# Gated linear attention on one output bank per product, with a TensorE wait between head pairs, against two banks and all heads side by side

## The chip, the cores and the metric

The kernel runs on one core of a Trainium2 chip. The number that counts is the device time of one execution, in microseconds (us); before the change it is 1069.15 us, the median of three runs (1068.89 to 1069.89).

## The reference, cut to what matters

Two residual layers over 1024 tokens of width 1024, in float32. The first layer projects the normalised input once and feeds two head groups: sparse softmax attention that keeps 256 keys per query (group A), and chunked gated linear attention (group B, "GLA" here). The second is a recurrent block. Only GLA is touched. It has 4 heads with keys of 64 and values of 128 numbers, and cuts the 1024 tokens into 16 chunks of 64:

```python
q_dec = qc * jnp.exp(G)
k_dec = kc * jnp.exp(-G)
k_tail = kc * jnp.exp(G_last - G)
A = jnp.einsum('bnihd,bnjhd->bnhij', q_dec, k_dec)
A = jnp.where(mask, A, 0.0)
o_intra = jnp.einsum('bnhij,bnjhv->bnihv', A, vc)
chunk_state = jnp.einsum('bnjhd,bnjhv->bnhdv', k_tail, vc)
decay = jnp.exp(G_last[:, :, 0])
def step(S, inp):
    d, u = inp
    return d[..., None] * S + u, S
...
o_inter = jnp.einsum('bnihd,bnhdv->bnihv', q_dec, S_prev)
return (o_intra + o_inter).reshape(b, s, h, dv)
```

Each head's output is then normalised over its 128 values and multiplied by a gate before the output projection.

## The kernel before, in words

Everything is written out by hand: each engine has its own instruction list, and semaphores are the only ties between them. Large products are split into a high and a low part (`hH`, `hL`, `wH`, `wL`) and done as three matmuls (lines 1586 to 1588, function `three`).

The stage around the change is the loop over `i` in 0 to 15 on TensorE (PE). Each turn does one half of a gate projection: 24 matmuls of 128x512 (`column_half`). Behind some of them it puts a piece of GLA for a tile `t` of 128 tokens (two chunks). `gla_at(t)` says where: `7*t//4+1` for the first piece, one turn later the second, three turns later (at most 15) the third. There are 8 tiles, so each piece comes 8 times:

- `gla_turn(t)`: two transposes (line 1731) that turn the keys, then four products of keys and queries, one per head, contracted over 64 rows (line 1736). Heads 0 and 2 lie on partitions 0 to 63, heads 1 and 3 on 64 to 127. They are issued in pairs, one from either half, into two PSUM banks (2 and 3).
- `gla_update(t)`: the new part of the state. Eight matmuls of 64 rows and 64 output columns (line 1746), four positions of the array at a time, into banks 6 and 7, 128 columns each.
- `gla_output(u)`: for each of two head pairs four 64x64 matmuls (queries with state, line 1764) and two 128x128 ones (masked products with values, line 1769), into banks 4 and 5.

The turned keys are written to the free half of bank 4, beside the output. So the output waits for ScalarE (ACT) to have copied the latest turned keys (`kn_ready`, copy on line 924), for ACT to have read the previous output (`o_out`), and for VectorE (DVE): the masked products (`att_ready`, line 1270) and the state (`st_ready`, line 1282).

DVE meanwhile works through a bisection that finds the 256th largest score of each query: the counts on line 1230, in groups of three. `beside(n)` puts `gla_step(t)` between them: one masked copy, then for each of the two chunks two multiply-adds over 128 partitions that advance the state; each chunk waits for the update (`u_full`), and from the fourth chunk on for an earlier output (`o_full`), since four state buffers go round.

ACT evicts the gate halves (lines 945, 948), converts weights (line 769), copies turned keys (924), and reads outputs (932, 935). Behind the loop PE computes the first two query and key projections (`pair_part`), ACT rounds them (line 968), DVE forms their low part (line 1357), and the softmax attention begins (line 1674).

## Time and profile before

| | |
|---|---|
| median of three runs | 1069.15 us (1068.89 to 1069.89) |
| profiled execution: its own time | 1069.15 us |
| profiled execution: span of the instructions | 1067.4 us |
| PE busy | 985.2 us, 92% |
| weight loads busy (overlap PE) | 800.3 us, 75% |
| DVE busy | 679.1 us, 64% |
| ACT busy | 458.8 us, 43% |
| GpSimd busy | 272.2 us, 25% |
| mean granted TensorE clock | 0.972 |

The profile is of one execution. Its own time lies 1.75 us above the span, which runs from the first to the last recorded instruction. Shares are averages over stages with different limits: the GLA pieces all lie between 294 and 405 us, and what they cost has to be read there.

One reading aid: a float32 matmul leaves two records in the trace (two passes, of a high and a low part of the operand), so "x8" on line 1736 stands for four matmuls. The matmuls of `three` leave one record each.

### The profile page before, as it was taken

Reading aid. Unit: us, or ns where it says so; the run is one execution under the profiler, and the core shown is the slowest. Engines: PE = TensorE matmul, PEld = TensorE weight load, DVE = VectorE, ACT = ScalarE, POOL = GpSimd, SP = SyncE. Lnnn points to the kernel's source line nnn. Section 1 sums busy time; section 2 is a strip of 40 time slices with the busy share of each in tenths; the row PEclk is TensorE's granted clock in tenths of the full one; section 3 lists DMA queues with packets and bytes.
Section 4 is the critical chain, followed back from the end, with each engine's and each line's share of the span. In section 5 each row is a group of like instructions: output and inputs, shape, how many; then the busy total and the mean of one; then the engine's idle time right before and its main releaser. Section 6 shows DMA issues by size and latency. Waiting matters only on the chain.

```text
span 1067.4 us, 14745 instructions
## 1 busy us (share of the span) xinstructions
PE 985.2 (92%) x5706; PEld 800.3 (75%) x5706; DVE 679.1 (64%) x1190; ACT 458.8 (43%) x780; POOL 272.2 (25%) x199
## 2 busy tenths in 40 slices
PE   4997789989999899689999877999999999999997
PEld 3885669968877677467777565888888888888885
DVE  5313769997969688973555462467358575789252
ACT  6323552244433324334454564344337272766121
POOL 1310203201233322313132285121232131306200
PEclk8998999989999999989999998999999999999999
DMA  8251101200132223101010244222221111012152
GB/s 252 63 72 44 41 1 41 60 20 21 39 90 80 80 89 119 41 25 31 25 53 18 100 168 142 113 81 98 75 64 51 48 42 58 20 39 99 60 197 80
DMA packets 71740, 75.83 MB, mean 71 GB/s; under 512 B 5065, under 2 KB 58361, under 8 KB 71673
## 3 DMA queue, kind: packets, MB, share of 16 engines
q1 hardware_dynamic: 70400, 73.30, 21.9%
q10 hardware_dynamic: 1272, 1.62, 1.3%
q8 instruction: 44, 0.72, 0.3%
q14 instruction: 24, 0.19, 0.1%
HBM read 58.13 MB, written 16.25 MB: 70 GB/s over the span
## 4 chain that ended last, share of the span: by engine, by line
PE 81%; DVE 8%; ACT 5%; issue 3%; POOL 1%; DMA 1%; ACTq 0%; DVEq 0%; SPq 0%; POOLq 0%
PE ps L1586 23%; PE ps L1588 22%; PE ps L1587 22%; PE ps L1833 3%; PE ps L1817 2%; PE ps L1674 2%; DVE prob L1369 1%; PE ps L1676 1%; PE ps L1675 1%; ACT relu L862 1%; PE ps L1769 1%; DVE rank L1332 1%; DVE rank L1331 1%; DMA small<-in_gate_b 1%; POOL score L693 1%
## 5 line engine op out<-in xcount | busy, mean ns | idle before, releaser
L1586 PE MATMUL ps<-hH,wH 128*128 128x512 f32 x384 | 158.1, 412 | 16.7 <-DVE qkL L1357 11.6
L1230 DVE TENSOR_SCALAR_CACHE_REDUCE junk<-score,cand 128x384 bf16<-128x384 f32 (+2 forms) x192 | 169.6, 942 | 1.2
L1588 PE MATMUL ps<-hH,wL 128*128 128x512 f32 x384 | 151.8, 395 | 0.0
L1587 PE MATMUL ps<-hL,wH 128*128 128x512 f32 x384 | 151.4, 394 | 0.0
L613 POOL TENSOR_TENSOR wL<-raw,wH 128x1024 fp32r<-128x1024 f32 x32 | 77.2, 2417 | 155.6 <-ACT wH L769 155.6
L1586 PEld LDWEIGHTS ps<-hH,wH 128*128 128x128 f32 x384 | 73.2, 191 | 36.2 <-issue 22.3
L1586 PE MATMUL ps<-h1H,w_slot_H 128*128 128x512 f32 x256 | 99.8, 390 | 0.0
L1588 PE MATMUL ps<-h1H,w_slot_L 128*128 128x512 f32 x256 | 99.6, 389 | 0.0
L1587 PE MATMUL ps<-h1L,w_slot_H 128*128 128x512 f32 x256 | 99.6, 389 | 0.0
L1588 PEld LDWEIGHTS ps<-hH,wL 128*128 128x128 f32 x384 | 73.0, 190 | 16.0
L1587 PEld LDWEIGHTS ps<-hL,wH 128*128 128x128 f32 x384 | 73.4, 191 | 13.0
L1586 PE MATMUL ps<-wH,hH 128*128 128x256 f32 x256 | 73.9, 289 | 0.0
L610 POOL TENSOR_TENSOR w_slot_L<-raw,w_slot_H 128x1024 fp32r<-128x1024 f32 x16 | 41.3, 2585 | 125.0 <-ACT w_slot_H L765 125.0
L1587 PE MATMUL ps<-wL,hH 128*128 128x256 f32 x256 | 72.9, 285 | 0.0
L1588 PE MATMUL ps<-wH,hL 128*128 128x256 f32 x256 | 72.7, 284 | 0.0
L974 ACT ACTIVATE prob<-prob,small 128x128 f32<-128x128 f32 (+7 forms) x64 | 49.7, 777 | 47.9 <-DVE small L1375 47.9
L985 ACT ACTIVATE pT<-ps 128x512 f32<-128x512 f32 (+3 forms) x96 | 41.9, 488 | 56.9 <-PE ps L1817 56.6
L1369 DVE CUSTOM_DVE_ANT_0 prob<-ps,score 128x384 f32<-128x384 f32 (+5 forms) x48 | 42.8, 891 | 31.0 <-POOL score L693 24.6
L693 POOL TENSOR_TENSOR score<-nearm,near 128x256 f32<-128x256 bf16 x48 | 31.8, 676 | 95.3 <-DVE small L1369 94.8
L1586 PEld LDWEIGHTS ps<-h1H,w_slot_H 128*128 128x128 f32 x256 | 48.1, 188 | 10.0 <-issue 0.2
L1587 PEld LDWEIGHTS ps<-h1L,w_slot_H 128*128 128x128 f32 x256 | 48.1, 188 | 10.0
L1588 PEld LDWEIGHTS ps<-h1H,w_slot_L 128*128 128x128 f32 x256 | 48.0, 188 | 9.9
(242 smaller groups left out, 2197.2 us busy)
## 6 DMA issues: line engine op xcount, KB each, us to landing
raw<-in_even_w_in SPq DMA_DIRECT2D x32, 512.0 KB, 4.0
xt<-in_x SPq DMA_DIRECT2D x16, 512.0 KB, 5.6
raw<-in_odd_w_in SPq DMA_DIRECT2D x16, 512.0 KB, 3.9
gate_d<-gst SPq DMA_DIRECT2D x16, 256.0 KB, 2.3
raw_row<-in_even_w_out SPq DMA_DIRECT2D x8, 512.0 KB, 3.5
x_d<-xt SPq DMA_DIRECT2D x8, 512.0 KB, 2.6
raw_row<-in_odd_w_out SPq DMA_DIRECT2D x8, 512.0 KB, 3.3
xt<-x_d SPq DMA_DIRECT2D x8, 512.0 KB, 5.0
```

The costliest lines, as they stand in the source:

```text
L610: pool.tensor_tensor(w_slot_L[s][:, :, :], raw[:, c % 2, :, :], w_slot_H[s][:, :, :].bitcast(F32), ALU.subtract).then_inc(w_lo, 1)
L613: pool.tensor_tensor(wL[:, s, :, :], raw[:, c % 2, :, :], wH[:, s, :, :].bitcast(F32), ALU.subtract).then_inc(w_lo, 1)
L693: pool.tensor_tensor(dst, nearm[:, qb, NEAR - w:NEAR], near[:, p % 2 * 2 + e, NEAR - w:NEAR], ALU.add).then_inc(near_ready, 1)
L974: act.activation(prob[:, i, 0:w], prob[:, i, 0:w], ACT.Exp, bias=nmx[:, c:c + 1], accum_out=lsum[:, c:c + 1]).then_inc(exp_done[e], 1)
L985: act.activation(pT[:, e, 0:m * P], ps[:, TURN_BANK[e], 0:m * P], ACT.Copy).then_inc(turn_out, 1)
L1230: return steps(dve.tensor_scalar(junk1[:, j % 3, 0:(qb + 1) * P], score_of(qb), threshold, None, op, ALU.add, accum_out=dst[:, j:j + 1]))
L1369: dve.tensor_tensor_reduce(out=prob[:, i, 0:w].rearrange("p (b w) -> p b w", b=banks), in0=ps[:, b:b + banks, 0:wb], in1=mask_of(qb).rearr ...
L1586: pe.matmul(dst, lH, rH, start=k == 0, stop=False)
L1587: pe.matmul(dst, lH, rL, start=False, stop=False)
L1588: return pe.matmul(dst, lL, rH, start=False, stop=k == nk - 1)
L1674: yield pe.matmul(ps[:, b + i, 0:wb], qh, kh[:, cols], start=True, stop=False)
L1833: both = [pe.matmul(ps[e * A_DIM:(e + 1) * A_DIM, 7, 0:P], v[:, kb, (2 * p + e) * A_DIM:(2 * p + e + 1) * A_DIM], pT[:, e, i * P:(i + 1) * ...
```

## The change

All products of a tile's four heads go to one bank: the key-query products to bank 3, the output of tile `u` to bank 4 or 5 in turn, and the turned keys to bank 2. Heads are computed in the order 0, 2, 1, 3, the two on the lower partitions first; behind the second, `own` makes PE wait until that matmul is complete before it begins on the upper partitions. The state update becomes four matmuls of 64 rows, 128 output columns and 256 columns of values, of which DVE uses the diagonal halves; DVE therefore updates each chunk in four multiply-adds over 64 partitions instead of two over 128. The semaphores follow: the output no longer waits for the copied keys, and only for the output before the previous one; the update counts by chunk.

```diff
         def keys_out(t):
             act.wait_ge(kn_full, t + 1)
             if t >= 2:
-                act.wait_ge(u_full, 4 * (t - 1))
-            act.activation(kn[:, t % 2, :, :], ps[:, O_BANK, NEAR:2 * NEAR].rearrange("p (a n) -> p a n", a=2), ACT.Copy).then_inc(kn_ready, 1)
+                act.wait_ge(u_full, 2 * (t - 1))
+            act.activation(kn[:, t % 2, :, :], ps[:, 2, 0:2 * P].rearrange("p (a n) -> p a n", a=2), ACT.Copy).then_inc(kn_ready, 1)
 
         def gla_result(u):
             act.wait_ge(o_full, u + 1)
+            b = 4 + u % 2
...
-            act.activation(g_st[:, u % 2, :].rearrange("p (j e n) -> p e j n", j=2, e=2),
-                           ps[:, O_BANK:O_BANK + 2, 0:NEAR].rearrange("p e (j n) -> p e j n", j=2), ACT.Copy)
+            act.activation(g_st[:, u % 2, :], ps[:, b, :], ACT.Copy)
...
         def gla_step(t):
             dve.wait_ge(gla_const, 4)
-            dve.wait_ge(att_full, 2 * (t + 1))
+            dve.wait_ge(att_full, t + 1)
...
-                dve.wait_ge(u_full, 4 * (t + 1))
+                dve.wait_ge(u_full, c + 1)
...
                 for pr in range(2):
-                    ins = dve.scalar_tensor_tensor(state[:, (c + 1) % 4, pr, :], state[:, c % 4, pr, :], decay[:, pr, c:c + 1],
-                                                   ps[:, 6 + c % 2, pr * B_VAL:(pr + 1) * B_VAL], ALU.mult, ALU.add)
+                    for e in range(2):
+                        rows = slice(64 * e, 64 * e + 64)
+                        ins = dve.scalar_tensor_tensor(state[rows, (c + 1) % 4, pr, :], state[rows, c % 4, pr, :],
+                                                       decay[rows, pr, c:c + 1],
+                                                       ps[rows, 6 + c % 2, pr * 2 * B_VAL + e * B_VAL:pr * 2 * B_VAL + (e + 1) * B_VAL],
+                                                       ALU.mult, ALU.add)
...
-            outputs = sum(gla_at(u)[2] < gla_at(t)[0] for u in range(NT))
-            if outputs:
-                pe.wait_ge(o_out, outputs)
             for pr in range(2):
-                last = pe.transpose(ps[:, O_BANK, NEAR + pr * P:NEAR + (pr + 1) * P], bqk[:, 2 + pr, toks], ident[:, :])
+                last = pe.transpose(ps[:, 2, pr * P:(pr + 1) * P], bqk[:, 2 + pr, toks], ident[:, :])
             last.then_inc(kn_full, 1)
             if t:
                 pe.wait_ge(att_ready, t)
-            for pr in range(2):
-                both = [pe.matmul(ps[:, ATT_BANK + e, pr * P:(pr + 1) * P], kdec[64 * e:64 * e + 64, pr, toks],
-                                  bqk[64 * e:64 * e + 64, pr, toks], start=True, stop=True) for e in range(2)]
-            for ins in both:
-                ins.then_inc(att_full, 1)
+            for h in (0, 2, 1, 3):
+                rows = slice(h % 2 * 64, h % 2 * 64 + 64)
+                last = pe.matmul(ps[:, 3, h * P:(h + 1) * P], kdec[rows, h // 2, toks], bqk[rows, h // 2, toks],
+                                 start=True, stop=True)
+                if h == 2:
+                    own(last)
+            last.then_inc(att_full, 1)
 
         def gla_update(t):
             pe.wait_ge(kn_ready, t + 1)
-            if t:
-                pe.wait_ge(st_ready, 2 * t)
-            for pr in range(2):
-                four = [pe.matmul(ps[64 * e:64 * e + 64, 6 + cc, pr * P:(pr + 1) * P],
-                                  kn[64 * cc:64 * cc + 64, t % 2, pr, 64 * e:64 * e + 64],
-                                  bv[64 * cc:64 * cc + 64, t, (2 * pr + e) * B_VAL:(2 * pr + e + 1) * B_VAL],
-                                  start=True, stop=True) for cc in range(2) for e in range(2)]
-            for ins in four:
-                ins.then_inc(u_full, 1)
+            for cc in range(2):
+                c = 2 * t + cc
+                if c >= 2:
+                    pe.wait_ge(st_ready, c - 1)
+                rows = slice(cc * CHUNK, (cc + 1) * CHUNK)
+                for pr in range(2):
+                    last = pe.matmul(ps[:, 6 + cc, pr * NEAR:(pr + 1) * NEAR], kn[rows, t % 2, pr, :],
+                                     bv[rows, t, pr * NEAR:(pr + 1) * NEAR], start=True, stop=True)
+                last.then_inc(u_full, 1)
 
         def gla_output(u):
             pe.wait_ge(att_ready, u + 1)
             pe.wait_ge(st_ready, 2 * u + 1)
-            pe.wait_ge(kn_ready, sum(gla_at(t)[0] <= gla_at(u)[2] for t in range(NT)))
-            if u:
-                pe.wait_ge(o_out, u)
-            for pr in range(2):
-                cols = slice(pr * B_VAL, (pr + 1) * B_VAL)
+            if u >= 2:
+                pe.wait_ge(o_out, u - 1)
+            for h in (0, 2, 1, 3):
+                cols = slice(h * B_VAL, (h + 1) * B_VAL)
+                rows = slice(h % 2 * 64, h % 2 * 64 + 64)
                 for cc in range(2):
                     c = 2 * u + cc
-                    for e in range(2):
-                        pe.matmul(ps[cc * CHUNK:(cc + 1) * CHUNK, O_BANK + e, cols],
-                                  bqk[64 * e:64 * e + 64, pr, c * CHUNK:(c + 1) * CHUNK],
-                                  state[64 * e:64 * e + 64, c % 4, pr, :], start=True, stop=False)
-                for e in range(2):
-                    h = 2 * pr + e
-                    last = pe.matmul(ps[:, O_BANK + e, cols], att[:, u % 2, h, :], bv[:, u, h * B_VAL:(h + 1) * B_VAL],
-                                     start=False, stop=True)
+                    out_rows = slice(cc * CHUNK, (cc + 1) * CHUNK)
+                    pe.matmul(ps[out_rows, 4 + u % 2, cols],
+                              bqk[rows, h // 2, c * CHUNK:(c + 1) * CHUNK], state[rows, c % 4, h // 2, :],
+                              start=True, stop=False)
+                last = pe.matmul(ps[:, 4 + u % 2, cols], att[:, u % 2, h, :], bv[:, u, cols], start=False, stop=True)
+                if h == 2:
+                    own(last)
             last.then_inc(o_full, 1)
```

In what order the instructions stand on TensorE, at turn 5 of the loop (update of tile 2, then output of tile 1), before. `kn` are the turned keys, `bv` the values, `bqk` the queries, `att` the masked products.

```order
L1746 MATMUL ps<-bv,kn 64x128 [waits st_ready,kn_ready]
L1746 MATMUL ps<-bv,kn 64x128 x7
L1764 MATMUL ps<-state,bqk 64x128 [waits kn_ready,o_out,st_ready,att_ready]
L1764 MATMUL ps<-state,bqk 64x128 x3
L1769 MATMUL ps<-bv,att 128x128 x2
L1764 MATMUL ps<-state,bqk 64x128 x4
L1769 MATMUL ps<-bv,att 128x128 x2
```

The same place after the change:

```order
L1750 MATMUL ps<-bv,kn 128x256 [waits st_ready,kn_ready]
L1750 MATMUL ps<-bv,kn 128x256
L1750 MATMUL ps<-bv,kn 128x256 [waits st_ready]
L1750 MATMUL ps<-bv,kn 128x256
L1765 MATMUL ps<-state,bqk 64x128 [waits st_ready,att_ready]
L1765 MATMUL ps<-state,bqk 64x128
L1768 MATMUL ps<-bv,att 128x128
L1765 MATMUL ps<-state,bqk 64x128 x2
L1768 MATMUL ps<-bv,att 128x128
L1765 MATMUL ps<-state,bqk 64x128 [waits pe_step]
L1765 MATMUL ps<-state,bqk 64x128
L1768 MATMUL ps<-bv,att 128x128
```

The eight small updates have become four wide ones, the two runs of 64x64 work and 128x128 work have become four of each (the fourth follows below the piece), and the output has lost the waits for the copied keys and the last output and gained one for its own step in the middle.

On TensorE at turn 4 (first piece of tile 2, then output of tile 0), before:

```order
L1731 MATMUL ps<-ident,bqk 128x128 [waits kn_ready]
L1731 MATMUL ps<-ident,bqk 128x128
L1736 MATMUL ps<-bqk,kdec 128x128 [waits att_ready]
L1736 MATMUL ps<-bqk,kdec 128x128 x3
L1764 MATMUL ps<-state,bqk 64x128 [waits kn_ready,st_ready,att_ready]
L1764 MATMUL ps<-state,bqk 64x128 x3
```

The same place after the change:

```order
L1730 MATMUL ps<-ident,bqk 128x128 [waits kn_ready]
L1730 MATMUL ps<-ident,bqk 128x128
L1736 MATMUL ps<-bqk,kdec 128x128 [waits att_ready]
L1736 MATMUL ps<-bqk,kdec 128x128
L1736 MATMUL ps<-bqk,kdec 128x128 [waits pe_step]
L1736 MATMUL ps<-bqk,kdec 128x128
L1765 MATMUL ps<-state,bqk 64x128 [waits st_ready,att_ready]
```

Here the output stood right behind the transposes and waited for the copy of what they had just turned; now it does not, and the four key-query products are cut in two by the wait for PE's own step.

## Rows read from the trace of the kernel before

**Rows 1.** The page's chain that ended last, shares by engine.

```profile
PE 81%; DVE 8%; ACT 5%; issue 3%; POOL 1%; DMA 1%; ACTq 0%; DVEq 0%; SPq 0%; POOLq 0%
```

**Rows 2.** Timeline, 414 to 418 us: start, us, engine, what, count, idle before and releaser.

```profile
415.07 0.17 DVE L1325 TENSOR_SCALAR need<-cnt 128x6 f32<-128x6 f32 x1
415.15 0.58 ACT L968 ACTIVATE qkH<-ps 128x512 fp32r<-128x512 f32 x1
415.85 0.69 DVE L1357 SCALAR_TENSOR_TENSOR qkL<-ps,qkH 128x512 fp32r<-128x512 f32 x1 [0.60 <-ACT qkH L968]
415.95 0.39 PE L1588 MATMUL ps<-hH,wL 128*128 128x512 f32 x1
416.38 0.60 ACT L968 ACTIVATE qkH<-ps 128x512 fp32r<-128x512 f32 x1 [0.64 <-PE ps L1588]
```

**Rows 3.** Waits, 286 to 416.4 us: who waited for whom; total us, times, longest.

```profile
DVE state L1282 <- PE ps L1769: 16.5, 4, 7.8
ACT g_st L932 <- DMA gla_d<-g_st: 14.9, 3, 6.5
DVE state L1282 <- PE ps L1746: 7.9, 4, 5.1
PE ps L1764 <- ACT kn L924: 3.5, 3, 1.7
```

**Rows 4.** Timeline of PE at turn 5, update and output.

```profile
323.84 0.67 PE L1746 MATMUL ps<-bv,kn 64*64 64x128 f32 x16
324.32 0.40 PE L1764 MATMUL ps<-state,bqk 64*64 64x128 f32 x8
324.65 0.71 PE L1769 MATMUL ps<-bv,att 128*128 128x128 f32 x4
325.29 0.45 PE L1764 MATMUL ps<-state,bqk 64*64 64x128 f32 x8
325.67 0.71 PE L1769 MATMUL ps<-bv,att 128*128 128x128 f32 x4
326.14 0.48 PE L1586 MATMUL ps<-hH,wH 128*128 128x512 f32 x1
```

**Rows 5.** The same, of a stretch that holds only the first three of line 1769's records.

```profile
324.65 0.60 PE L1769 MATMUL ps<-bv,att 128*128 128x128 f32 x3
```

**Rows 6.** Timeline of PE at turn 6, products of keys and queries.

```profile
331.99 0.71 PE L1736 MATMUL ps<-bqk,kdec 64*128 64x128 f32 x8
332.64 0.50 PE L1586 MATMUL ps<-hH,wH 128*128 128x512 f32 x1
```

**Rows 7.** Timeline at turn 4, ACT's key copy and what waits for it.

```profile
315.79 0.39 ACT L924 ACTIVATE kn<-ps 128x256 f32<-128x256 f32 x1
316.29 0.24 PEld L1764 LDWEIGHTS ps<-state,bqk 64*64 64x64 f32 x8 [0.84 <-issue]
```

**Rows 8.** Timeline of PE at turn 3, an update alone.

```profile
308.44 0.67 PE L1746 MATMUL ps<-bv,kn 64*64 64x128 f32 x16
309.04 0.50 PE L1586 MATMUL ps<-hH,wH 128*128 128x512 f32 x1
```

**Rows 9.** Timeline at turn 11, first piece and output.

```profile
371.88 0.51 PE L1764 MATMUL ps<-state,bqk 64*64 64x128 f32 x8 [1.73 <-ACT kn L924]
374.98 0.74 PE L1586 MATMUL ps<-hH,wH 128*128 128x512 f32 x1
```

**Rows 10.** Windows: stretch, its us, busy us of PE, PEld, DVE, ACT, POOL, granted clock, DMA, GB/s.

```profile
371.90:375.00 3.10, 3.10 (x25) 2.31 (x25) 0.00 (x0) 0.00 (x0) 2.16 (x1) 0.54 0.76 196
376.00:410.00 34.00, 34.00 (x229) 26.90 (x228) 32.80 (x82) 10.76 (x37) 9.86 (x6) 1.00 0.25 75
```

**Rows 11.** Timeline of DVE, state updates of tiles 2 and 7.

```profile
328.53 1.30 DVE L1282 SCALAR_TENSOR_TENSOR state<-state,small,ps 128x128 f32<-128x128 f32 x4
396.18 0.61 DVE L1282 SCALAR_TENSOR_TENSOR state<-state,small,ps 128x128 f32<-128x128 f32 x2 [0.56 <-PE ps L1746]
```

**Rows 12.** Timeline of PE, the last update's start.

```profile
395.36 0.67 PE L1746 MATMUL ps<-bv,kn 64*64 64x128 f32 x16
```

More of the change, by code:

```diff
@@ L375, in evictions @@
         return conv, i + 1 - conv
-    ATT_BANK, O_BANK = 2, 4
     S_BANK = [2, 4]
@@ L931, in gla_result @@
                 act.wait_ge(gla_out[u % 2], 16 * (u // 2))
-            act.activation(g_st[:, u % 2, :].rearrange("p (j e n) -> p e j n", j=2, e=2),
-                           ps[:, O_BANK:O_BANK + 2, 0:NEAR].rearrange("p e (j n) -> p e j n", j=2), ACT.Copy)
+            act.activation(g_st[:, u % 2, :], ps[:, b, :], ACT.Copy)
             for h in range(B_HEADS):
-                ins = act.activation(gjunk[:, h, :], ps[:, O_BANK + h % 2, h // 2 * B_VAL:(h // 2 + 1) * B_VAL], ACT.Square,
+                ins = act.activation(gjunk[:, h, :], ps[:, b, h * B_VAL:(h + 1) * B_VAL], ACT.Square,
                                      accum_out=gssq[:, u * B_HEADS + h:u * B_HEADS + h + 1])
@@ L1266, in gla_step @@
             dve.wait_ge(gla_const, 4)
-            dve.wait_ge(att_full, 2 * (t + 1))
+            dve.wait_ge(att_full, t + 1)
             if t >= 2:
                 dve.wait_ge(o_full, t - 1)
-            dve.copy_predicated(att[:, t % 2, :, :].rearrange("p (j e) n -> p e j n", j=2),
-                                tri[:, :].unsqueeze(1).unsqueeze(1).to_broadcast([P, 2, 2, P]),
-                                ps[:, ATT_BANK:ATT_BANK + 2, 0:NEAR].rearrange("p e (j n) -> p e j n", j=2)).then_inc(att_ready, 1)
+            dve.copy_predicated(att[:, t % 2, :, :], tri[:, :].unsqueeze(1).to_broadcast([P, B_HEADS, P]),
+                                ps[:, 3, :].rearrange("p (h n) -> p h n", h=B_HEADS)).then_inc(att_ready, 1)
             for c in (2 * t, 2 * t + 1):
```

## The prediction, as it was put on record

> **What bounds the kernel now.** I began with the page's chain that ended last. Its shares by engine give PE 81% and DVE 8% [rows 1], so time added to PE counts unless it lies where another engine ends last. The GLA pieces lie between 294 and 405 us, so the second view is the timeline just behind them, where the stage hands over. DVE ends its bisection with the small instruction at 415.07, then sits idle 0.60 us for ACT's rounding of the first query projection; ACT itself waits 0.64 us for PE before it can round the second, at 416.38 [rows 2]. So PE ends this stage last, and the others are ready about a microsecond before. What PE loses in the GLA pieces moves everything behind by as much. The third view is the waits of the stage. DVE waited 24.4 us in 8 waits for PE (16.5 for an output, 7.9 for an update), which is slack; PE waited in 3 places for ACT's key copy, 3.5 us in all, which is loss [rows 3]. ACT's 14.9 us for the store of earlier results matter only through its rounding at 415.15, which ends at 415.73, 0.6 us ahead of PE's last matmul of that stage [rows 2, 3].
>
> **How a piece is priced.** The timeline of turn 5 shows the GLA work as blocks of one array shape [rows 4]. A float32 matmul is two passes. Three passes of line 1769 last 0.60 us and four 0.71 us [rows 4, 5], so a further pass of 128 columns costs 0.11 us. The block of four begins at 324.65 and the next shape at 325.29, so 0.64 us: 0.31 us for one pass with filling and emptying, and 3 times 0.11. When the same shape follows (325.67 to 326.14) it is 0.47, so a change of shape costs 0.17 to 0.20 us. Emptying is bounded by the last pass's own length: 0.71 less 0.44 between the first and last start is 0.27, and 0.20 of that is seen before the next block starts (0.64 less 0.44).
>
> **Key-query products, 8 times.** Before: 8 passes in pairs from 331.99 to 332.64, 0.65 us [rows 6], about what 4 serial passes of line 1769 take (0.64). So a pair costs what one costs. After: two matmuls on the same rows, 4 serial passes, their last start 0.44 us into the block; then PE must see its own completion: 0.27 us of the last pass and the time from a signal to a weight load. That has one row: the key copy ends at 315.79 + 0.39 = 316.18 and the load starts at 316.29, 0.11 us [rows 7]. Then a second block of 0.64. Sum 0.44 + 0.38 + 0.64 = 1.46, which is 0.81 more than before, times 8: 6.5 us. Bounds: without any signal time 5.6, with 0.22 instead of 0.11 7.4.
>
> **State update, 8 times.** Before, four positions at once: 0.60 us when a projection follows (308.44 to 309.04) [rows 8], 0.48 when the output follows with the same 64x64 shape (323.84 to 324.32) [rows 4]; four of either kind is 4.3 us. After: four matmuls of 256 columns, 8 passes of 0.22 us (twice 0.11). No row shows two matmuls on one half of the rows followed by two on the other, so I bound it. If the two chunks run fully side by side, 4 passes: 0.10 + 3 x 0.22 = 0.76 to the last start, and 0.31 to empty, 1.07 us. If nothing overlaps, 8 passes: 0.10 + 7 x 0.22 + 0.31 = 1.95 us. Between them: matmuls start in the order in which they stand, so that the third can start with the second but not before it; then three matmul lengths count (3 x 0.44) and the block is 1.50. I take that, since in rows 4 and 6 everything that overlaps stands next to each other. 8 x 1.50 is 12.0; in turns 2 and 9 the update follows the key-query block of the same shape and saves 0.3 each. 11.4 less 4.3 is 7.1 us; bounds 3.7 and 10.7.
>
> The Trainium skill (TensorE: Matmul & The Clock Gate, "Part 3: Packing small matmuls") says that matmuls keep their order in start and end, and that only weight loads are pulled ahead. By that rule the middle case, 1.50 us, holds; the 16 records in 0.67 us that rows 4 show agree, as neighbours in that list have different positions. They don't exclude the other ends.
>
> **Output, 8 times.** Before: 324.32 to 326.14, 1.82 us, 1.85 when a shape change stands ahead [rows 4]. After: per head one block of two 64x64 matmuls on the same rows but different output halves, then one 128x128 matmul. Before, four 64x64 matmuls including such pairs took 0.38 us (325.29 to 325.67), so two take about 0.37. The 128x128 matmul has 2 passes: 0.31 + 0.11 = 0.42. Four heads: 4 x 0.79 = 3.16, less 0.17 as the projection behind has the last shape. The own wait replaces 0.20 of emptying by 0.38: plus 0.18. Sum 3.17, 1.33 more than before, times 8: 10.6 us. What is new here is mostly the number of shape changes: four a tile before, eight now. Bounds: 9.7 without any signal time; 13.1 if two 64x64 matmuls cost as much as a 128x128 one (4 x 0.05) and the signal takes twice 0.11.
>
> The Trainium skill (TensorEngine Tiling (Array Packing), "Tiling Modes") states that changing the tiling mode drains the engine, and (same page, "Restrictions and Gotchas") that row tiles may not use one PSUM bank at the same time, which software must see to. The 0.17 to 0.20 us at each change of shape in rows 4 agree with the first. Without a price for the four more changes a tile (8 x 4 x 0.18 = 5.8 us) the sum would end at 1082.5 us.
>
> **What goes.** The three waits for the key copy: 3.5 us by rows 3 and a little more by weight loads, since the output no longer stands behind it. At turn 11 the last of them is followed by an output at the lower clock (granted 0.54 from 371.9 to 375.0 [rows 10]): 371.88 to 374.98 is 3.10 us instead of 1.85 [rows 9], and the projection behind begins slowly too, some 0.25. Without the idle 1.73 us ahead I expect that stretch at full clock: 1.5 us. Together 5.0 us.
>
> **DVE.** The 15 chunk updates of two multiply-adds each become 15 of four. Four in a row take 1.30 us and two 0.61 [rows 11], so the cost per instruction is about 0.31, and I take the same for 64 partitions, as each still runs over 128 columns: 15 chunks x 2 more x 0.31 = 9.3 us. It fits in 24.4 us of waits. The tightest place is the end: PE goes from the last update (395.36 [rows 12]) to its last matmul (415.95 + 0.39) in 21.0 us, and gains 1.0 for the update and two outputs of 1.33, 24.6 us. DVE has from 396.18 to 415.24 19.1 us, starts about 1.0 later and has 0.6 more for the one chunk update left: 20.7 of 24.6. What covers DVE's extra work is PE's own slowness; if it were gone, DVE would end the stage, up to 3 us later than PE.
>
> ACT reads one bank instead of two with as many elements: nothing. The looser waits on `o_out` and `st_ready` ended no idle time of PE: nothing.
>
> **Sum.** 6.5 + 7.1 + 10.6 - 5.0 = 19.2 us on PE, all ahead of 416 us where PE ends last. The profiled execution took 1069.15 us (span 1067.4 and 1.75 around it), which is also the median, so 1069.15 + 19.2 = 1088.3 us. With the low ends 5.6 + 3.7 + 9.7 - 5.0 it is 1083.2; with the high ends 7.4 + 10.7 + 13.1 - 5.0 it is 1095.4.
>
> **The rivals.**
> - *Chunks of the update fully side by side.* For it: rows 4 show four positions busy at once. Against: there they are neighbours. It takes 8 x 0.43 = 3.4 us off: 1084.9 us.
> - *The low clock comes back.* The pieces now hold more gaps, and turns 4, 9 and 11 join two or three of them. For it: the one low stretch of this stage stands behind a piece with a gap [rows 9, 10]. Against: turn 5's piece, which also stops at each shape, ran as fast as the others. At 3.10 against 1.85 us a piece of 3.2 us grows by 2.1; three such are 6.4: 1094.7 us.
> - *DVE ends the stage.* Its waits for outputs are longer now, and each of its steps is later by 0.6 to 1.2 us. Against: the sum above. 1091 us.
> - *Not slower, on the other side.* PE's passes on the same rows could follow each other so closely that a pair costs what it did side by side, as would be if the paired passes of line 1736 were in truth already serial. Then only the 16 own waits are left, 16 x 0.18 = 2.9 us, against 5.0 saved: 1067.1 us. It decides where a block of 4 passes costs under half of a block of 8. Against: 8 paired passes last 0.71 us, the same as 4 single ones [rows 4, 6].
>
> **Chances.** The forecast with its middle case 0.50, the side-by-side update 0.18, the low clock 0.15, DVE 0.10, not slower 0.03, and 0.04 for still more than that. Predicted 1088.3 us; the range 1081.5 to 1095.5 reaches over the first four. About 0.2% (2 us) is what a measurement here tells from no change. Faster by over 0.2% 0.01, within it 0.02, slower 0.97.
>
> **What would show it.** In the changed profile: key-query blocks of about 1.46 us with a break in the middle, updates of 1.5, outputs of about 3.2; no wait of PE for the key copy; clock 1.0 at turn 11; DVE still idle ahead of line 1357's first instruction, and PE's last matmul ahead of the attention at about 435 us. The forecast is wrong if the update block is near 1.07 or 1.95, if a granted clock near 0.5 shows between 300 and 430 us, or if DVE's line 1357 starts with no idle time ahead of it. A total that fits while the three blocks do not would also count against it.

## The result and the profile after

After the change the kernel takes 1088.59 us (median of 4 runs, 1086.76 to 1089.56), against 1069.3 us (1068.89 to 1069.89) for the one before on the same chip: 1.0175 times as long, 95% interval 1.0157 to 1.0192. A second set of the same two gave 1.015 (1.0132 to 1.0168). The forecast was 1088.3 us. The total fits; the steps under it fit less well.

| | before | after |
|---|---|---|
| profiled execution, own time | 1069.15 | 1089.96 |
| its span | 1067.4 | 1088.2 |
| PE, weight loads, DVE, ACT busy | 985.2, 800.3, 679.1, 458.8 | 1011.9, 817.2, 696.0, 458.8 |
| mean granted TensorE clock | 0.972 | 0.964 |
| ahead of the first key transposes | 294.7 | 297.1 |
| from there to the first softmax matmul ("the stage") | 123.2 | 139.4 |
| all behind that | 649.6 | 651.7 |

The last three rows come from the timeline of PE: the first transposes start at 294.68 and 297.09 us, the first softmax matmul at 417.84 and 436.53. The change touches only the stage, and that grew by 16.3 us. The other 4.5 us of this pair of profiles lie where both kernels issue the same instructions. In a second profile of the changed kernel the part ahead was 294.6 us, the stage 139.5 and the rest 650.5, so what lies outside the stage came out 3.6 us shorter there. I therefore take 16.3 us as the price of the change. It rests on one profile of before and two of after, each with one low-clock stretch (a stretch in which TensorE is granted about half its clock) in the stage, worth some 1.5 us.

The page of the changed kernel, busy times and the shares by engine of the chain that ended last:

```profile
PE 1011.9 (93%) x5642; PEld 817.2 (75%) x5642; DVE 696.0 (64%) x1220; ACT 458.8 (42%) x780; POOL 272.1 (25%) x199
PE 82%; DVE 8%; ACT 5%; issue 3%; POOL 1%; DMA 1%; DVEq 0%; SPq 0%; POOLq 0%; ACTq 0%
```

PE is still the bound [rows 1], with 64 records fewer and 26.7 us more of busy time. The timeline of PE at turn 5, the place of rows 4 (start, us, engine, what, count):

```profile
329.76 1.14 PE L1750 MATMUL ps<-bv,kn 64*128 64x256 f32 x8
330.83 0.44 PE L1765 MATMUL ps<-state,bqk 64*64 64x128 f32 x4
331.20 0.49 PE L1768 MATMUL ps<-bv,att 128*128 128x128 f32 x2
331.62 0.43 PE L1765 MATMUL ps<-state,bqk 64*64 64x128 f32 x4
331.98 0.49 PE L1768 MATMUL ps<-bv,att 128*128 128x128 f32 x2
332.53 0.44 PE L1765 MATMUL ps<-state,bqk 64*64 64x128 f32 x4
...
333.92 0.47 PE L1588 MATMUL ps<-hH,wH 128*128 128x512 f32 x1
```

Read the starts. (What the two records of a float32 matmul hold is shown by no run; only their number and their lengths are used.) The update takes 1.07 us (329.76 to 330.83; before 0.48), the output 3.09 us (330.83 to 333.92; before 1.82) [rows 4]. A 128x128 matmul has its next shape 0.42 us behind its start, except in the middle, where PE waits for its own step: 331.98 to 332.53 is 0.55. And the key-query products at turn 6, the place of rows 6:

```profile
339.80 1.48 PE L1736 MATMUL ps<-bqk,kdec 64*128 64x128 f32 x8
341.21 0.50 PE L1588 MATMUL ps<-hH,wH 128*128 128x512 f32 x1
```

1.41 us instead of 0.65. The waits from 286 to 435 us (who waited for whom; total us, times, longest):

```profile
DVE state L1282 <- PE ps L1768: 12.7, 3, 6.0
DVE state L1282 <- PE ps L1750: 9.6, 2, 6.4
PEld ps L1736 <- PE ps L1736: 2.0, 8, 0.2
PEld ps L1765 <- PE ps L1768: 2.0, 8, 0.2
```

The three waits of PE for the key copy [rows 3] are gone. New are PE's own: 8 and 8, some 0.2 us each for the weight load. DVE's waits for PE hardly fell (24.4 to 22.3 us), although DVE had more to do, as PE's pieces were later too.

### The profile page after: what moved, and what is told of

The parts are those of the page before. It is cut to its first block, busy times and chain, and to the rows that moved or that the text cites. A ratio compares the mean times of both kernels' runs of the same rounds, so it can differ in the third digit from the quotient of the medians.

```text
span 1088.2 us, 14635 instructions
## 1 busy us (share of the span) xinstructions
PE 1011.9 (93%) x5642; PEld 817.2 (75%) x5642; DVE 696.0 (64%) x1220; ACT 458.8 (42%) x780; POOL 272.1 (25%) x199
## 4 chain that ended last, share of the span: by engine, by line
PE 82%; DVE 8%; ACT 5%; issue 3%; POOL 1%; DMA 1%; DVEq 0%; SPq 0%; POOLq 0%; ACTq 0%
PE ps L1588 23%; PE ps L1589 22%; PE ps L1590 22%; PE ps L1833 3%; PE ps L1817 2%; PE ps L1676 2%; DVE prob L1371 1%; PE ps L1768 1%; PE ps L1678 1%; PE ps L1765 1%; PE ps L1677 1%; ACT relu L861 1%; PE ps L1736 1%; DVE rank L1334 1%; DVE rank L1333 1%
## 5 line engine op out<-in xcount | busy, mean ns | idle before, releaser
L1588 PE MATMUL ps<-hH,wH 128*128 128x512 f32 x384 | 159.7, 416 | 16.5 <-DVE qkL L1359 10.9
L1218 DVE SCALAR_TENSOR_TENSOR score<-relu,wq,score 128x384 f32<-128x384 f32 (+5 forms) x42 | 42.1, 1002 | 21.5 <-ACT relu L861 18.0
```

The source lines that it names most:

```text
L1218: dve.scalar_tensor_tensor(score_of(qb), relu[:, n % 2, 0:w], wq[:, qb, h:h + 1], score_of(qb), ALU.mult, ALU.add).then_inc(acc_done, 1)
L1588: pe.matmul(dst, lH, rH, start=k == 0, stop=False)
```

## The experiments

"The stage" is the stretch of the table above, taken from one profile each, so a difference below about 1.5 us between two of them says little. By estimate a stretch of 3.4 us with a granted clock of 0.56 costs 3.4 x 0.44 = 1.5 us. It falls at other places in other kernels, so it is given where it matters. The runs of before that stood beside the experiments had medians of 1069.6 to 1071.0 us. The last digits of line numbers differ between kernels.

### The changed kernel with the update as before

```diff
         def gla_update(t):
-            for cc in range(2):
...
-                for pr in range(2):
-                    last = pe.matmul(ps[:, 6 + cc, pr * NEAR:(pr + 1) * NEAR], kn[rows, t % 2, pr, :],
-                                     bv[rows, t, pr * NEAR:(pr + 1) * NEAR], start=True, stop=True)
+            for pr in range(2):
+                four = [pe.matmul(ps[64 * e:64 * e + 64, 6 + cc, pr * P:(pr + 1) * P],
...
```

DVE's chunk update is again two multiply-adds over 128 partitions.

> The changed kernel with one part undone: the state update is again eight matmuls of 64x64 with 128 columns, all four positions in turn, and the vector engine again updates a chunk in two multiply-adds. Theory A (in the changed profile the wide update block lasts 1.07 us, both chunks side by side): before an output the block goes back to about 0.5 us plus one shape change, before a projection to 0.60; over 8 tiles PE's stage from the first transposes to the first softmax product gets 3.5 to 4 us shorter, from 139.4 to about 135.7 us, and the time is 0.3% below the changed kernel. Theory B (the sum on record, a wide block of 1.50): 7.1 us shorter, about 132.3 us.

Measured: 1081.8 us (1080.95 to 1082.96), 1.0097 of before (1.008 to 1.0114). The stage is 136.86 us, with one more low-clock stretch than the changed kernel has; less 1.5 for that it is 135.4, 4.1 below 139.45. The update is back at 0.48 and 0.60 us. DVE's part was changed back as well, but here as in the changed kernel PE ends the stage. So the wide update costs about 4 us, which is 8 x 1.07 less 4.3 and what two joined pieces save (below), and not the 7.1 of the forecast.

### Before, with the key-query products of one row half first

```diff
-            for pr in range(2):
-                both = [pe.matmul(ps[:, ATT_BANK + e, pr * P:(pr + 1) * P], kdec[64 * e:64 * e + 64, pr, toks],
-                                  bqk[64 * e:64 * e + 64, pr, toks], start=True, stop=True) for e in range(2)]
+            both = []
+            for e in range(2):
+                for pr in range(2):
+                    last = pe.matmul(ps[:, ATT_BANK + e, pr * P:(pr + 1) * P], kdec[64 * e:64 * e + 64, pr, toks],
+                                     bqk[64 * e:64 * e + 64, pr, toks], start=True, stop=True)
+                both.append(last)
```

Two banks stay, and no wait is added.

> The kernel before, only the order of the four key-query products changed: both on the lower 64 rows first, then both on the upper, still into two banks and with no wait between. Theory A (each half of the rows takes its own matmuls as they come, however they are ordered): the block stays at 0.65 us, the time within 0.1% of before. Theory B (matmuls start in the order in which they stand, so only neighbours overlap): three matmul lengths instead of two, 0.65 + 0.22 = 0.87 us, 8 times: 1.7 us slower. Theory C (no overlap except between neighbours' single passes): about 1.0 us a block, 3 us slower.

Measured: 1070.17 us (1069.35 to 1071.42), 0.9995 of before (0.9985 to 1.0004). The timeline of PE, the products at turn 6:

```profile
333.96 0.72 PE L1738 MATMUL ps<-bqk,kdec 64*128 64x128 f32 x8
334.61 0.50 PE L1586 MATMUL ps<-hH,wH 128*128 128x512 f32 x1
```

0.65 us, the same as paired [rows 6]. Each half of the rows works through its own matmuls; that two matmuls for the lower half stand together ahead of two for the upper half costs nothing. The forecast's middle case for the update would have made it 0.87 us. (The stage was 121.7 us, 1.4 less than before, because the low-clock stretch of turn 11 did not come in this execution.) So the order alone is not what makes the changed block 0.76 us longer. What is left is the wait for PE's own step, which keeps the two halves from writing into the one bank at the same time. One bank without the wait was not run.

### The changed kernel with three own waits instead of one

```diff
-                if h == 2:
+                if h != 3:
                     own(last)
```

At both places, so 32 more waits.

> The changed kernel with PE waiting for its own step behind each of the first three heads instead of the second alone, in the key-query products and in the output: 2 + 2 more waits a tile, 32 in all. Theory A (a wait costs the last pass's end and the signal, about 0.3 us where the shape stays, and only 0.13 us where the shape changes anyway): key-query block 1.40 + 2 x about 0.32 = 2.05 us, output 3.09 + 2 x 0.13 = 3.35 us, over 8 tiles 7.2 us slower than the changed kernel, about 1095.8 us. Theory B (a wait costs the same at either place, 0.3 us): output 3.7 us, 10 us slower.

Measured: 1096.83 us (1093.88 to 1099.34), 1.0242 (1.0214 to 1.0269). The stage is 147.85 us, 8.4 more, of which 1.5 is one more low-clock stretch. The products at turn 6:

```profile
344.88 2.11 PE L1736 MATMUL ps<-bqk,kdec 64*128 64x128 f32 x8
346.93 0.50 PE L1588 MATMUL ps<-hH,wH 128*128 128x512 f32 x1
```

2.05 us, so two more waits cost 0.64, 0.32 each. Here the four matmuls already followed one another. The first wait costs 0.76, so by this measure 0.44 of it is the overlap of the two halves that it ends. The output went from 335.67 to 339.02, 3.35 instead of 3.09: two more waits cost 0.26, 0.13 each. An own wait costs more where the shape stays than where it changes. That fits a change of shape costing 0.17 to 0.20 us by itself [rows 4], as if the engine emptied there anyway. 8 x 0.64 + 8 x 0.26 = 7.2, seen 6.9.

### Before, with the output head by head

```diff
-            for pr in range(2):
+            for h in (0, 2, 1, 3):
+                pr, e = divmod(h, 2)
...
-                    for e in range(2):
-                        pe.matmul(ps[cc * CHUNK:(cc + 1) * CHUNK, O_BANK + e, cols],
+                    pe.matmul(ps[cc * CHUNK:(cc + 1) * CHUNK, O_BANK + e, cols],
...
```

Two banks, no own wait: this takes only the order of the changed kernel's output.

> The kernel before, only the output changed: head by head in the order 0, 2, 1, 3 (two 64x64 matmuls, then one 128x128), still into two banks, without PE's wait for itself and with all waits of before. It separates the price of the shape changes from that of the wait. Theory A (the output's extra 1.27 us a tile in the changed kernel is mostly eight shape blocks for four): output block about 2.96 us against 1.83, 8 x 1.13 = 9 us slower than before. Theory B (it is mostly the own wait and the one bank): block near 2.2 us, 3 us slower.

Measured: 1081.65 us (1077.79 to 1082.3), 1.0087 (1.0062 to 1.0111); stage 135.08, 11.9 more, about 3 of it from two more low-clock stretches. PE at turn 5, first and last of the output:

```profile
327.00 0.39 PE L1764 MATMUL ps<-state,bqk 64*64 64x128 f32 x4
...
329.66 0.49 PE L1767 MATMUL ps<-bv,att 128*128 128x128 f32 x2
329.91 0.47 PE L1586 MATMUL ps<-hH,wH 128*128 128x512 f32 x1
```

2.91 us instead of 1.82, with the same matmuls. Of the 1.27 us that the changed output costs, the order makes 1.09: four more changes of shape, and the heads' matmuls one after the other instead of side by side. These two are not separated here; at 0.17 to 0.20 us a change the former would be 0.7 to 0.8. The remaining 0.18 us go with the own wait and the single bank.

### Before, with like shapes of the output together

```diff
+            inside(0)
+            from_state(0)
+            from_state(1)
+            for t in range(NT):
+                if gla_at(t)[1] == gla_at(u)[2]:
+                    gla_update(t)
+            last = inside(1)
```

`inside` are the 128x128 matmuls of a pair, `from_state` the 64x64 ones; the update of the same turn stands between.

> The kernel before with the output's matmuls in another order, all results the same: first the two 128x128 products of the first head pair, then all eight 64x64 ones, the next tile's state update (64x64 too) where there is one, and last the two 128x128 ones of the second pair. Shape changes of a turn with update and output fall from 4 to 2, in the others from 4 to 2 or 3. Theory A (a shape change costs 0.17 to 0.20 us on PE, whatever stands around it): 14 changes less, 2.6 us faster. Theory B (the cost is in emptying between dependent blocks): no change beyond 0.1%.

Measured: 1068.59 us (1067.07 to 1072.32), 0.9977 (0.9966 to 0.9989). PE at turn 5:

```profile
326.07 0.60 PE L1770 MATMUL ps<-bv,att 128*128 128x128 f32 x4
326.60 0.67 PE L1763 MATMUL ps<-state,bqk 64*64 64x128 f32 x16
327.09 0.62 PE L1746 MATMUL ps<-bv,kn 64*64 64x128 f32 x16
327.63 0.71 PE L1770 MATMUL ps<-bv,att 128*128 128x128 f32 x4
328.10 0.47 PE L1586 MATMUL ps<-hH,wH 128*128 128x512 f32 x1
```

2.03 us for update and output, 2.30 before (323.84 to 326.14) [rows 4]: 0.27 us less with two changes of shape less. It is the opposite of the change, and it gains: 2.4 us against the 1070.99 us of before beside it, where 2.6 were expected. The stage went from 123.16 to 123.02 only, but with twice the time at the low clock (6.8 against 3.4 us), and the profiled execution was the longest of the set (1072.32 us).

### Before, with the key copy ahead of the gate on ScalarE

```diff
+            for t in range(NT):
+                if i == gla_at(t)[0]:
+                    keys_out(t)
...
-            for t in range(NT):
-                if i == gla_at(t)[0]:
-                    keys_out(t)
```

This asks what the removed waits are worth by themselves.

> The kernel before with one thing moved on the scalar engine: the copy of the turned keys stands right behind the copy of the gate half, ahead of the sigmoid and of the weight conversion. Nothing on TensorE changes. It takes the wait away that the changed kernel lost with its banks. Theory A (the three waits for the key copy, 0.72, 1.25 and 1.77 us, and the low clock behind the last, 1.5 us, are what the change gained): PE's stage from the first transposes to the first softmax product goes from 123.2 to about 118 us, the time to about 1064. Theory B (the low clock comes whatever the wait does, as it did in the changed kernel at the same turn): 3.7 us, about 1065.6.

Measured: 1070.9 us (1068.93 to 1073.27), 0.9999 (0.9989 to 1.001). Both theories missed: no gain, and a stage of 121.8 us. The timeline at the end of the stage:

```profile
415.05 0.17 DVE L1325 TENSOR_SCALAR need<-cnt 128x6 f32<-128x6 f32 x1
415.26 1.29 DVE L1357 SCALAR_TENSOR_TENSOR qkL<-ps,qkH 128x512 fp32r<-128x512 f32 x2
416.69 0.58 PE L1674 MATMUL ps<-qkH 64*128 64x256 f32 x2 [4.96 <-DVE qkL L1357]
```

PE left its last output at 400.56 us instead of 405.16 and was done with the projections at 411.7; then it waited 4.96 us for DVE, whose last bisection step stands at 415.05, as before (415.07) [rows 2]. DVE had waited 5.3 us less for PE (19.1 instead of 24.4) and had been busy 5.3 us more, with the same instructions. Nearly all of that lies in two small instructions on six numbers a partition: lines 1237 and 1239 took 12.4 us together in this stage, against 7.2 before. Why is the subject of the last experiment.

### Both of these together, and the changed kernel again

> The early key copy and the grouped shapes together, on the kernel before: a version meant to beat both. By the sums of the two, 3.7 to 5.2 and 2.6 us: 1061.5 to 1063 us.

Measured: 1069.88 us (1068.91 to 1074.0), 0.9996 (0.9983 to 1.0008). The stage is 120.39 us, PE waits 5.3 us for DVE, whose last bisection step `need` comes at 414.38: the same bound. The 1061.5 to 1063 us expected were missed, as the two gains were added up on TensorE alone.

> The changed kernel once more, unchanged, for the part of the difference that lies outside the stage. In the first pair of profiles the stage from the first transposes to the first softmax product grew by 16.3 us (123.2 to 139.4), what stands ahead of it by 2.4 and what stands behind by 2.1, with the same instructions. Theory A (those 4.5 us are where the low-clock stretches fall in one execution, not the change): the stage again grows by 16 to 16.5 us, the rest by another amount, from -2 to +5. Theory B (the change costs them too): again +2.4 and +2.1 within 0.3.

Measured: 1087.45 us (1085.77 to 1088.46), 1.015 (1.0132 to 1.0168), stage 139.46, which is again 16.3 us more. The part ahead is as long as before (294.6 us) and the part behind 0.9 us longer, not 2.4 and 2.1 us: theory A for the stage. The low-clock stretch stands at turn 4 in this execution (320.5 to 324.5 us) and turn 11's output runs at full clock, in 3.09 us.

### DVE's steps one place later

```diff
-                if n == 34 + 3 * t:
+                if n == 35 + 3 * t:
```

Here `n` numbers the bisection's groups of three counts. Each `gla_step` comes one group later, so that DVE waits less for PE. First with the early key copy alone, then with the output's new order too.

> The early key copy on the kernel before, and the vector engine's GLA steps one group of counts later (at n = 35 + 3t instead of 34 + 3t), so that it waits less for TensorE. The early copy alone took PE's waits away (PE left the last output at 400.56 instead of 405.16 us) but won nothing, and its vector engine ended the bisection at 415.05 us as before. Theory A (the vector engine, with its 24 us of waits for TensorE, was within a microsecond of ending the stage, and took over): now it ends near 412 and the stage falls from 121.8 to about 118.5 us, the time by 3 to 4 us against before, to about 1067 where before is 1071. Theory B (the time lies elsewhere, in ACT or in the low clock): no more than 1 us.

> Early key copy, grouped shapes and the later steps of the vector engine together. Theory A: the stage falls by a further 2 us against the version without grouped shapes, to about 116.5 us; the time is 5.5 to 7 us below before, ratio 0.994. Theory B (the vector engine still ends the stage): stage at 119 to 120 us, ratio 0.997 to 1.

Measured: 1069.87 us (1069.07 to 1070.78), 0.9998 (0.9989 to 1.0008), stage 121.58; and 1067.94 us (1065.58 to 1069.88), 0.9975 (0.9966 to 0.9984), stage 119.82. Both fell short. DVE no longer ends the stage (at its end PE waits only the 1.5 us of before), but PE now waits for DVE early on. PE at turn 4 in the second:

```profile
320.48 0.72 PE L1736 MATMUL ps<-bqk,kdec 64*128 64x128 f32 x8 [1.88 <-DVE att L1270]
```

In both profiles the wait is followed by a low-clock stretch of 3.4 us. So the next kernel puts the step of tile 1 back to its place:

> All three edits as in the version before, only the vector engine's step for tile 1 stands at its old place (n = 37). There TensorE had waited 1.9 us for the masked copy of tile 1 (at turn 4), followed by a low-clock stretch. Theory A (that wait and its low clock, about 3.5 us, stood between the version and its gain; then the vector engine ends the stage at about 118 us after its start): stage from 119.8 to 117.5 to 118.5 us, time 3.5 to 5 us below before, ratio 0.9955 to 0.997. Theory B (the vector engine gets as much later as TensorE gets earlier): stage stays at 119.8, ratio 0.9975.

Measured: 1064.58 us (5 runs, 1063.53 to 1067.5), 0.9955 of before (0.9939 to 0.9971), stage 116.55 us, no low clock in it. This version beats both kernels: by 0.45% the one before. Its timeline at the stage's end:

```profile
409.06 0.17 DVE L1325 TENSOR_SCALAR need<-cnt 128x6 f32<-128x6 f32 x1
411.04 1.42 DVE L1357 SCALAR_TENSOR_TENSOR qkL<-ps,qkH 128x512 fp32r<-128x512 f32 x2 [1.81 <-ACT qkH L968]
412.60 0.39 PE L1674 MATMUL ps<-qkH 64*128 64x256 f32 x2 [1.50 <-DVE qkL L1357]
```

DVE is done 1.8 us before it is needed, and PE waits only 1.50 us, as it did at this place before the change.

### What ate DVE's time: GpSimd at an eighth of its products

The kernel with the early key copy again, with DVE and GpSimd side by side:

```profile
387.03 2.38 POOL L613 TENSOR_TENSOR wL<-raw,wH 128x1024 fp32r<-128x1024 f32 x1
387.13 2.31 DVE L1239 SCALAR_TENSOR_TENSOR cand<-cand,rej 128x6 int32<-128x6 int32 x1
...
400.36 1.14 DVE L1230 TENSOR_SCALAR_CACHE_REDUCE junk<-score,cand 128x896 bf16<-128x896 f32 x1
401.21 2.40 POOL L613 TENSOR_TENSOR wL<-raw,wH 128x1024 fp32r<-128x1024 f32 x1
401.55 2.09 DVE L1237 TENSOR_SCALAR rej<-cnt 128x6 int32<-128x6 f32 x1
```

An instruction on six numbers a partition, 0.17 us alone, took 2.31 and 2.09 us, and ended 0.03 us after GpSimd's. The count on line 1230, whose end also lies beside GpSimd, kept the 1.14 us that it has elsewhere. The Trainium skill (SBUF — State Buffer, "Who interferes with whom") says that a DVE instruction with two SBUF inputs contends with a GpSimd instruction that reads SBUF, as does one in a two-port mode, which `tensor_scalar` can enter except in the form that writes out its accumulator; in such a mode whoever issues first keeps the shared port pair for the whole instruction and the other fully blocks. These rows agree: the two that were held began 0.10 and 0.34 us after GpSimd's, and the count, which has an accumulator, was not held. That the ports are the cause is the explanation of the Trainium skill; the experiment below tests only whether GpSimd's products are.

```diff
-                pool.tensor_tensor(gst[:, hf, :], gst[:, hf, :], g_sig[:, :], ALU.mult).then_inc(silu_done, 1)
+                pool.tensor_tensor(gst[:, hf, 0:16], gst[:, hf, 0:16], g_sig[:, 0:16], ALU.mult).then_inc(silu_done, 1)
```

The low part of the weights, too, is formed on 16 of each 128 columns only. The rest of both results is left out, so this kernel's output is not the reference's; it serves the timing alone.

> This is the kernel before with the key copies put ahead of the sigmoids (as in e4_keys_early), in which GpSimd does only an eighth of two of its products in this stage: the low part of the weights (line 613, 8 of its 9 in this stage) and the gate multiplication (line 673, 16 times). The rest of both results is left out, so the output is not the reference's. In e4_keys_early DVE's small instructions on lines 1237 and 1239, which take 0.17 us alone, took up to 2.3 us wherever a GpSimd product ran, and ended within 0.04 us of its end; together they took 12.4 us instead of 4.6. Theory L (GpSimd's products hold these DVE instructions, and this ate what the earlier key copy had saved): no instruction of these two lines takes over 0.5 us; after DVE's last wait for an output (about 376 us in e4) it loses 5.1 us less, so DVE's instruction need comes at about 410.5 instead of 415.05 us, PE waits under 2 us instead of 4.96 for DVE behind the stage, its first softmax matmul is at 413 to 414 instead of 416.69 us, and the time is about 3 us below e4_keys_early, 0.997 of before. Theory M (something else lengthens them, or DVE is bound by its own work and its waits for PE): need stays at 414 to 415 us, the softmax starts at 416.5, ratio 1.000.

Measured: 1066.14 us (1063.8 to 1066.4), 0.9965 of before (0.9952 to 0.9977), where the same kernel with GpSimd's full work had 0.9999. None of the 27 instructions took over 0.18 us. The timeline at the end:

```profile
409.31 0.17 DVE L1329 TENSOR_SCALAR need<-cnt 128x6 f32<-128x6 f32 x1
...
413.15 0.39 PE L1678 MATMUL ps<-qkH 64*128 64x256 f32 x2 [1.51 <-DVE qkL L1361]
```

`need` came 5.7 us earlier (expected: some 4.5), the wait is 1.51 instead of 4.96, the softmax starts at 413.15 instead of 416.69. Theory L holds: with GpSimd's products short, the earlier copy's gain on PE reaches the end of the stage. In the kernel with the copy and GpSimd's full work it had been eaten by DVE's small instructions beside GpSimd's. The cut removes all holding, also the 2.6 us of it (7.2 less 4.6) that the kernel before has, and may bring ScalarE forward too; before with short products but without the earlier copy was not run, so the 3.5 us are not all the copy's. The holding is also part of what made the version above quicker: its DVE lines 1237 and 1239 took 8.8 us together, against 12.5 in the one with the copy and the slots.

## Why the prediction was right, and where not

- **Direction and bound: right.** PE ended the stage before and ends it after; what its pieces gained in length came out at the end: 16.3 us.
- **Key-query products: right.** 1.46 us predicted, 1.41 measured; 8 x 0.76 is 6.1 of the 6.5 predicted. The kernel that changes only the order shows that this costs nothing. The one with more waits gives 0.32 us for a wait, where 0.38 was summed, and the overlap that the first wait ends makes the other 0.44.
- **State update: the term was mis-sized, and this is the step that failed.** The forecast took 1.50 us, on the ground that matmuls start in the order in which they stand, so that two matmuls for one half of the rows hold up those for the other half. Measured is 1.07 us, the forecast's lower bound to the hundredth (the two chunks fully side by side), which gives 3.9 instead of 7.1 us: 8 x 1.07 is 8.6, less 4.3 for the old updates, less 0.2 at each of turns 2 and 9. The kernel with the narrow update agrees with 4.1. This case stood among the rivals with a chance of 0.18, and by the forecast's own words it is wrong if the update block is near 1.07. The rule of the Trainium skill that was quoted for it (TensorE: Matmul & The Clock Gate, "Part 3: Packing small matmuls") is contradicted by this trace. PE at turn 2 of the changed kernel:

```profile
304.69 1.14 PE L1736 MATMUL ps<-bqk,kdec 64*128 64x128 f32 x5
305.47 0.48 PE L1750 MATMUL ps<-bv,kn 64*128 64x256 f32 x1
305.67 0.38 PE L1736 MATMUL ps<-bqk,kdec 64*128 64x128 f32 x2
...
305.89 0.27 PE L1736 MATMUL ps<-bqk,kdec 64*128 64x128 f32 x1
306.00 1.03 PE L1750 MATMUL ps<-bv,kn 64*128 64x256 f32 x6
306.96 0.50 PE L1588 MATMUL ps<-hH,wH 128*128 128x512 f32 x1
```

  All of line 1736 stands ahead of line 1750 in the program. Yet the first update, on the lower half of the rows, starts at 305.47, ahead of the last three passes of the key-query products, which are on the upper half. Each half keeps its own order here, but the two are not kept in order with each other. Turn 9, the other place where an update stands right behind the products, shows the same: 365.09 ahead of 365.19 and 365.41. The rows before could not show it, as there neighbours always stood on different halves.
- **Output: right.** 3.17 us predicted, 3.09 measured, 8 x 1.27 = 10.2 against 10.6. The head-by-head kernel confirms that most of it is the order, 1.09 of the 1.27 us. How much of that is the changes of shape stays open.
- **What goes: half right.** The three waits are gone, 3.7 us with the weight loads, but the low clock was not saved. The window at turn 11 of the changed kernel (stretch, us, busy us of PE, PEld, DVE, ACT, POOL, granted clock, DMA, GB/s):

```profile
386.20:389.60 3.40, 3.40 (x13) 2.57 (x13) 1.66 (x6) 1.63 (x9) 0.59 (x1) 0.56 0.61 154
```

  The same 3.4 us at a granted clock of 0.56 as before [rows 10], now behind a piece with gaps instead of behind a wait; the output there took 3.77 us (383.58 to 387.35). So 3.7 us went and not 5.0. In the second profile turn 11 did run at full clock, as forecast, but the stretch stood at turn 4 instead, and the stage was as long. The term that failed is the 1.5 us for the clock: either way a granted clock near 0.5 shows between 300 and 430 us, one of the forecast's signs of being wrong. The rival that expected three such stretches was wrong too.
- **DVE: right that it doesn't end the stage, wrong on the slack.** By the forecast 24.6 us from PE's last update on stood against 20.7 of work, with DVE idle ahead of its first low part. The end of the stage in the changed kernel:

```profile
433.36 0.17 DVE L1327 TENSOR_SCALAR need<-cnt 128x6 f32<-128x6 f32 x1
433.56 0.69 DVE L1359 SCALAR_TENSOR_TENSOR qkL<-ps,qkH 128x512 fp32r<-128x512 f32 x1
435.07 0.60 ACT L967 ACTIVATE qkH<-ps 128x512 fp32r<-128x512 f32 x1 [1.72 <-PE ps L1590]
435.69 0.69 DVE L1359 SCALAR_TENSOR_TENSOR qkL<-ps,qkH 128x512 fp32r<-128x512 f32 x1 [1.44 <-ACT qkH L967]
```

  There is no idle time at 433.56: DVE was late for the first half and on time only for the second, which PE released through ACT. By the forecast's own words (it is wrong if that line "starts with no idle time ahead of it") this point is a miss. The slack was lost ahead of the last update, where the forecast had DVE waiting for PE as before; behind it DVE took 18.9 us, not more than the 19.1 of before. DVE's last wait for PE ended at 387.83 us, and from there it worked without a break. Two things weigh there. A further multiply-add costs 0.39 us and not 0.31: line 1282 has 30 instructions with 9.0 us busy before and 60 with 20.7 after, 11.7 instead of 9.3 over the whole stage. And GpSimd held DVE longer, 11.2 us in the two small instructions against 7.2 before. DVE and GpSimd of the changed kernel ahead of the last update:

```profile
404.96 1.29 POOL L672 TENSOR_TENSOR gst<-gst,g_sig 128x512 f32<-128x512 f32 x1 [8.56 <-ACT g_sig L947]
405.50 0.78 DVE L1236 TENSOR_SCALAR rej<-cnt 128x6 int32<-128x6 f32 x1
406.20 2.40 POOL L612 TENSOR_TENSOR wL<-raw,wH 128x1024 fp32r<-128x1024 f32 x1
406.31 2.31 DVE L1238 SCALAR_TENSOR_TENSOR cand<-cand,rej 128x6 int32<-128x6 int32 x1
414.59 1.41 DVE L1282 SCALAR_TENSOR_TENSOR state<-state,small,ps 64x128 f32<-64x128 f32 x4
```

  Against 0.17 us alone, 0.61 + 2.14 = 2.75 us are lost there, and DVE comes to the last update at 414.59, 2.5 us after PE had finished it (412.05), where before it had waited for it [rows 11].
- **The sum.** 6.1 + 3.9 + 10.2 - 3.7 = 16.5 us by the measured blocks, and the stage grew by 16.3; the forecast was 19.2. It was too high by the 3.2 us of the update and by 0.8 in the two others, too low by 1.3 for the clock. The medians still differ by 19.3 us in the first set and by 16.5 us in the second. The profiles suggest where the other 3 us of the first set lie: outside the stage the same instructions took 4.5 us more than before in one execution and 0.9 in the other. What moves them is not shown. So that 1088.59 us stands 0.3 us from the forecast is partly luck: the stage's growth was forecast 2.9 us too high, and errors outside the sum made up for it.

## What to carry to other kernels

Price small matmuls by blocks of one array shape, not by their number: in this kernel each change of shape costs about 0.2 us and each wait of TensorE for its own matmul 0.13 to 0.32 us, and 0.44 more where it ends the overlap of two row halves. Matmuls on different halves of the rows, into different banks, took no longer with both of one half first than in alternation. What a removed wait is worth is decided by the engine that is next: here 4.6 us on TensorE came to nothing while small VectorE instructions were held beside GpSimd's. A total that fits says little while its terms have not been compared one by one.

## What was not expected of the hardware

- Matmuls on one half of the rows start ahead of earlier-standing ones on the other: 305.47 us before 305.67 and 305.89, and 1.07 us for two chunks of 4 passes each.
- TensorE's wait for its own matmul costs 0.32 us between matmuls of one shape that follow one another anyway, 0.13 us where the shape changes (the kernel with three waits).
- VectorE's `tensor_scalar` and two-input instructions on 6 columns last up to 2.31 us instead of 0.17 beside a GpSimd `tensor_tensor`, and end 0.02 to 0.04 us after it. One that starts first is not held: 0.17 us at 324.72, GpSimd's product beginning at 324.82, in the kernel with the early copy. Counts with an accumulator keep their time, and so do state updates that read PSUM: 0.61 us for two at 340.70, wholly beside a product there. With GpSimd's products at an eighth all 27 stay under 0.18 us.
- A multiply-add over 64 partitions takes as long as one over 128: line 1282 has a mean of 345 ns in the one and 343 ns in the other.
- A stretch of 3.4 us at a granted clock of about 0.56 comes in or behind some pieces with gaps or waits and not others; which ones differs between executions of the same kernel (turn 11 and turn 4 in the two of the changed kernel). What decides it stays open.
